# Sixteen memory key and value tiles: weight split at the head of each tile's work, row blocks turned one tile later

**Profiler page.** One profiled execution on the slowest core, in us unless ns is written; L12 is line 12 of the kernel. 1 busy time (PEld: TensorE's weight loads), 2 busy tenths in 40 slices (PEclk: granted clock), 3 DMA queues, 4 the chain that ended last, 5 costly groups with the idle time before them and its releaser, 6 DMA issues.

```text
span 3653.0 us, 54238 instructions
## 1 busy us (share of the span) xinstructions
PE 3336.0 (91%) x21206; PEld 3145.9 (86%) x21206; DVE 1423.0 (39%) x2108; ACT 1025.8 (28%) x1435; POOL 341.5 (9%) x255
## 2 busy tenths in 40 slices
PE   7986889798989999999899985897989899999997
PEld 5984459697989999999889964796979899999996
DVE  1465553615342222223503456846154422122226
ACT  2123451514231111111423335525141411111112
POOL 1675101000100000001100020020001000000001
PEclk9997999999999999999999997999999999999998
DMA  4675751316111111111122135323161111111112
GB/s 135 195 233 164 230 172 50 121 46 230 47 32 48 47 46 46 46 46 38 51 82 64 52 103 188 122 64 99 57 237 46 35 46 46 46 46 47 46 39 59
DMA packets 368678, 324.07 MB, mean 89 GB/s; under 512 B 19953, under 2 KB 309154, under 8 KB 368020
## 3 DMA queue, kind: packets, MB, share of 16 engines
q1 hardware_dynamic: 348463, 299.86, 26.5%
q10 hardware_dynamic: 19940, 21.96, 1.8%
q0 software_dynamic: 144, 0.52, 0.0%
HBM read 291.89 MB, written 30.74 MB: 88 GB/s over the span
## 4 chain that ended last, share of the span: by engine, by line
PE 78%; DVE 7%; issue 4%; ACT 3%; DMA 3%; POOL 2%; SPq 1%; ACTq 0%; DVEq 0%; POOLq 0%
PE ps L331 66%; POOL kpage L1128 2%; PE ps L1732 2%; PE ps L346 1%; PE ps L1468 1%; DVE spl_w L316 1%; PE ps L1710 1%; PE ps L1058 1%; PE ps L723 1%; PE ps L1078 1%; PE ps L1005 1%; PE ps L1221 1%; DVE x L1513 1%; ACT x L1527 1%; DMA vpage<-in_cache_fox_v 1%
## 5 line engine op out<-in xcount | busy, mean ns | idle before, releaser
L331 PE MATMUL ps<-xs,spl_w 128*128 128x344 f32 x12456 | 1987.5, 322 | 31.5 <-DVE spl_w L316 13.0
L331 PEld LDWEIGHTS ps<-xs,spl_w 128*128 128x128 f32 x12456 | 1981.6, 190 | 34.2 <-issue 19.2
L316 DVE TENSOR_TENSOR spl_w<-raw_w,spl_w 128x1024 fp32r<-128x1024 f32 x268 | 336.0, 1254 | 747.8 <-ACT spl_w L312 743.8
L331 PE MATMUL ps<-hs,spl_w 128*128 128x344 f32 x3168 | 500.6, 320 | 0.0
L331 PEld LDWEIGHTS ps<-hs,spl_w 128*128 128x128 f32 x3168 | 499.8, 188 | 0.0
L312 ACT CAST spl_w<-raw_w 128x1024 fp32r<-128x1024 f32 x268 | 279.5, 1043 | 352.0 <-PE ps L331 333.4
L1948 DVE TENSOR_TENSOR sum_x<-sq,ps 128x1032 f32<-128x1032 f32 x44 | 54.1, 1229 | 351.5 <-PE ps L331 351.5
L1932 ACT CAST hs<-sum_x 128x1032 f32 (+1 forms) x44 | 46.5, 1056 | 472.1 <-DVE sum_x L1948 472.1
L1452 POOL MEMSET sum_x<- 128x1032 f32 x6 | 5.8, 960 | 1717.8 <-DVE hs L1950 1438.1
L1128 POOL TENSOR_TENSOR kpage<-kpage,qb 128x1024 f32<-128x1024 f32 x64 | 157.6, 2488 | 78.4 <-DMA kpage<-in_cache_fox_k 78.1
L1436 ACT ACTIVATE sq<-x 128x1032 f32 (+1 forms) x48 | 51.3, 1068 | 394.4 <-DVE x L1418 223.7
(11 more groups left out here) (385 smaller groups left out, 2795.9 us busy)
## 6 DMA issues: line engine op xcount, KB each, us to landing
kpage<-in_cache_fox_k SPq DMA_DIRECT2D x128, 256.0 KB, 3.6
vpage<-in_cache_fox_v SPq DMA_DIRECT2D x128, 256.0 KB, 3.0
raw_w<-in_w_gate SPq DMA_DIRECT2D x44, 512.0 KB, 3.9
raw_w<-in_w_up SPq DMA_DIRECT2D x44, 512.0 KB, 3.8
mkv<-in_cache_mem_k SPq DMA_DIRECT2D x16, 1024.0 KB, 9.1
raw_w<-in_w_down SPq DMA_DIRECT2D x32, 512.0 KB, 3.6
raw_w<-in_w_in_cd SPq DMA_DIRECT2D x28, 512.0 KB, 3.8
spill_d<-acc ACTq DMA_DIRECT2D x16, 516.0 KB, 2.7
```

What stands on the lines that cost most here:

```text
L316: dve.tensor_tensor(spl_w[:, s, 1], raw_w[:, s], spl_w[:, s, 0].bitcast(F32), ALU.subtract).then_inc(lo_ready, 1)
L331: mm = pe.matmul(ps[:, 3 * s + t, 0:width], spl_w[:, s, a, k], part[:, k, width * t:width * (t + 1)], start=(k == 0 and step == 0), stop=( ...
```

**Starting point.**

- median of three runs: 3654.12 us (3652.75 to 3656.74)
- profiled execution: 3654.79 us, span 3653.0 us
- TensorE matmul busy: 3336.0 us, 91% of the span
- VectorE busy, ScalarE busy: 1423.0 us (39%), 1025.8 us (28%)
- memory products, 768 matmuls: 102.2 us busy, 28.7 us idle before them, most of it on VectorE's split (16.5 us)
- memory stage of the first layer: first product starts at 648.17 us, the query projection at 722.04 us
- memory stage of the second layer: first product starts at 2485.03 us, the query projection at 2558.79 us

**Task.**

```python
def _mem_kv(mem, wk, wv):
    b, m, _ = mem.shape                       # 1, 256, D_MODEL = 1024
    return (mem @ wk).reshape(b, m, MEM_HEADS, MEM_HD), (mem @ wv).reshape(b, m, MEM_HEADS, MEM_HD)

def reference(...):
    ...
    for i in range(DEPTH):                    # DEPTH = 2
        ...
        yp = _post(yp, mix_p, ln_mix_g[i], ln_mix_b[i])      # LayerNorm(alpha x + mixer)
        mk, mv = _mem_kv(mem_prompt, w_xk[i], w_xv[i])       # both are outputs too
        yp = _post(yp, _cross_attn(yp, mk, mv, w_xq[i], w_xo[i]), ln_x_g[i], ln_x_b[i])
        ...
```

**Modification.** All 16 tiles of a layer are unrolled into one sequence (before: loops of four pairs, for keys and for values). TensorE turns tile m-1 behind the product of tile m. ScalarE, once a tile's product is done, first splits the next weight of that slot, then copies the result out, and behind every even tile applies the norm's gain. VectorE's turn begins with the low part of that weight; then comes the norm's scale (even tile) or shift and low part (odd tile), and the copy of the previous tile's rows last. The amounts of computation and of data are as before.

```diff
--- before.py
+++ after.py
@@ -1586,68 +1586,69 @@
             for q, w in enumerate((wk, wv)):
                 loop(sp, 4, lambda i: load_pair(sp, g0 + 4 * q + i, w[:, :, ds(256 * i, P)], w[:, :, ds(256 * i + P, P)]))
+        N_MEM = 16
+
+        def mem_tile(L, m):
+            return m % 2, G0[f"mem{L}"] + m // 2
+
         def pe_memory(pe, L, ln):
             pe.wait_ge(sem("mem_lo"), 2 * (L + 1))
             pe.wait_ge(sem("ln_dve_step"), 2 * NB * (ln + 1))
-            g0 = G0[f"mem{L}"]
-            for q in range(2):
-                def body(i):
-                    g = g0 + 4 * q + i
-                    for s in range(2):
-                        product_tile(pe, s, g, mem_s, n=1, width=NMEM)
-                    for s in range(2):
-                        src = v_tmp[:, s]
-                        pe.wait_ge(set_free[s], g + 1)
-                        pe.wait_ge(sem("mem_rows"), 16 * L + 8 * q + 2 * i + s + 1)
-                        for a in range(2):
-                            mm = pe.transpose(ps[:, 6 + s, P * a:P * (a + 1)],
-                                              src[:, P * a:P * (a + 1)], ident[:])
-                        mm.then_inc(sem("mem_rowsT"), 1)
-                loop(pe, 4, body)
+
+            def turn(m):
+                s, g = mem_tile(L, m)
+                pe.wait_ge(set_free[s], g + 1)
+                pe.wait_ge(sem("mem_rows"), N_MEM * L + m + 1)
+                for a in range(2):
+                    mm = pe.transpose(ps[:, 6 + s, P * a:P * (a + 1)], v_tmp[:, s, P * a:P * (a + 1)], ident[:])
+                mm.then_inc(sem("mem_rowsT"), 1)
+
+            for m in range(N_MEM):
+                s, g = mem_tile(L, m)
+                product_tile(pe, s, g, mem_s, n=1, width=NMEM)
+                if m:
+                    turn(m - 1)
+            turn(N_MEM - 1)
         def act_memory(act, L, ln):
-            g0 = G0[f"mem{L}"]
-            for q in range(2):
-                def body(i):
-                    g = g0 + 4 * q + i
-                    for s in range(2):
-                        split_hi(act, 1 - s, g + s)
-                        act.wait_ge(tile_done, 2 * g + s + 1)
-                        act.wait_ge(sem("mem_rowsT"), 16 * L + 8 * q + 2 * i + s + 1)
-                        if q == 0:
-                            act.copy(chunk(mkT, 2 * i + s), ps[:, 3 * s, 0:NMEM]).then_inc(sem("mkT_ready"), 1)
-                        act.copy(v_tmp[:, s], ps[:, 3 * s, 0:NMEM]).then_inc(set_free[s], 1)
-                    act_norm_affine(act, ln, 4 * q + i)
-                loop(act, 4, body)
+            split_hi(act, 1, G0[f"mem{L}"])
+            for m in range(N_MEM):
+                s, g = mem_tile(L, m)
+                act.wait_ge(tile_done, 2 * g + s + 1)
+                if m < N_MEM - 1:
+                    split_hi(act, s, g + 1)
+                act.wait_ge(sem("mem_rowsT"), N_MEM * L + m + 1)
+                if m < DC:
+                    act.copy(mkT[:, m], ps[:, 3 * s, 0:NMEM]).then_inc(sem("mkT_ready"), 1)
+                act.copy(v_tmp[:, s], ps[:, 3 * s, 0:NMEM]).then_inc(set_free[s], 1)
+                if s == 0:
+                    act_norm_affine(act, ln, m // 2)
         def dve_memory(dve, L, ln):
-            g0 = G0[f"mem{L}"]
+
+            def rows(m):
+                dve.wait_ge(sem("mem_rowsT"), N_MEM * L + m + 3)
+                dst = (mk_nat if m < DC else mem_n[:])[:, :, P * (m % DC):P * (m % DC + 1)]
+                dve.tensor_copy(dst, ps[:, 6 + m % 2, 0:2 * P].rearrange("p (a n) -> p a n", a=2)).then_inc(sem("mem_rows"), 1)
+
             dve_norm_scale(dve, ln, 0)
             dve_norm_shift(dve, ln, 0)
-            for q in range(2):
-                def body(i, last=False):
-                    g = g0 + 4 * q + i
-                    split_lo(dve, 1, g)
-                    split_lo(dve, 0, g + 1)
-                    if not last:
-                        dve_norm_scale(dve, ln, 4 * q + i + 1)
-                        dve_norm_shift(dve, ln, 4 * q + i + 1)
-                    for s in range(2):
-                        m = 16 * L + 8 * q + 2 * i + s
-                        dve.wait_ge(sem("mem_rowsT"), m + 3)
-                        dst = (mk_nat if q == 0 else mem_n[:])[:, :, ds(P * (2 * i + s), P)]
-                        dve.tensor_copy(dst, ps[:, 6 + s, 0:2 * P].rearrange("p (a n) -> p a n", a=2)).then_inc(sem("mem_rows"), 1)
-                    dve_norm_lo(dve, ln, 4 * q + i)
-                if q == 0:
-                    loop(dve, 4, body)
+            split_lo(dve, 1, G0[f"mem{L}"])
+            for m in range(N_MEM):
+                s, g = mem_tile(L, m)
+                if m < N_MEM - 1:
+                    split_lo(dve, s, g + 1)
+                k = m // 2
+                if s == 0:
+                    if k + 1 < DC:
+                        dve_norm_scale(dve, ln, k + 1)
                 else:
-                    loop(dve, 3, body)
-                    body(3, last=True)
+                    if k + 1 < DC:
+                        dve_norm_shift(dve, ln, k + 1)
+                    dve_norm_lo(dve, ln, k)
+                if m:
+                    rows(m - 1)
+            rows(N_MEM - 1)
```

**Estimate beforehand.** No engine was full before; afterwards TensorE needs about 7.0 us a pair, VectorE about 6.9. Seven pairs' 11 to 13.5 us and the end's 2 were taken as 12 to 16 per layer, 24 to 32 together, likeliest 27: 3627 us, range 3618 to 3638.

**After the run.** The edit saved 0.99% of the run time.

| | before | after |
|---|---|---|
| median of four runs | 3655.43 us (3652.75 to 3658.40) | 3619.77 us (3616.57 to 3621.97) |
| ratio, with its 95% interval | | 0.9901 [0.9885, 0.9917] |
| profiled execution; span | 3654.79 us; 3653.0 us | 3620.3 us; 3618.5 us |
| memory products: idle before them, both layers | 28.7 us | 13.5 us |
| first layer's memory stage, first product to first query product | 73.87 us | 58.21 us |

The kernel became 35.7 us faster. 30.2 us of it are the two memory stages of the profiled executions: 73.87 - 58.21 + 73.76 - 59.22.

What follows compares the result with a forecast made beforehand.

Steps and rivals of the forecast that it cites:

- the prediction's first step: Memory stage: a slot's cast and subtraction (1.04 + 1.22 us) start when its product ends, some 3.9 us before TensorE needs them.
- a second, separate gain: Memory stage, turns: each comes one product after its row block's copy, ending a wait made by order; ScalarE's copy cost 0.76 us.
- The steady pair: Memory stage, pair of tiles: 7.0 to 7.4 us instead of 8.95; seven such pairs save 11 to 13.5 us per layer.
- nearly full: VectorE in a pair of tiles: two splits, three chunk passes and two short row copies make about 6.9 us.
- The first pair: Start of the memory stage: its 7.45 us of products hardly change.
- The end of the stage: Last chunk's low part, for which TensorE idles 3.44 us, moves from behind tile 15's copy to behind tile 14's; valued 2 us.
- The rival, colliding loads: Memory stage: both slots' loads overlap, landing in twice 3.8 us; about 3667 us; slower by over 0.2% given chance 0.02.
- A slot's ring: Memory stage, one weight slot: load, cast and subtraction, 3.8 + 1.04 + 1.22 = 6.1 us, fits within a pair.
- The total: Whole kernel: memory stages of both layers save 24 to 32 us, likeliest 27, giving 3627 us.

**Why the prediction held, and where its terms were off.**

- **The main cause.** The kernel became 35.7 us faster mainly because ScalarE's cast of the next weight no longer stands behind the norm's two gain passes (2.5 us), so that TensorE hardly waits for the subtraction that follows the cast. That was the prediction's first step, and it held. With the cast alone put back behind copies and norm the changed kernel took 3656.44 us instead of 3619.77, no better than before. Part of this loss is a lower granted clock rather than waiting: in the first layer the 24 products of four tiles took about 4.6 us instead of 3.1, some 6 of the 17 us that its stage lost. With the cast moved ahead of the norm in the kernel before (loops written out, turns in pairs as ever) the two stages, each from its first memory product to the first query product, together took 124.74 us; with the loops written out alone they took 141.90, in the original 147.63, in the changed kernel 117.43. So along this path 5.7 us of the 30.2 us come from writing out the loops, which the prediction does not name, and 17.2 us from the cast's place together with VectorE's low part of the chunk, which moved behind the subtraction with it, since it waits for the norm too (ahead of the subtraction it held TensorE up by 0.25 us of the 1.38 us that it waited in a pair). The last 7.3 us come from the rest: the later turns, the cast ahead of the copies too, VectorE's new order and the earlier end of the norm, which no run separates along this path. The Trainium skill (PSUM — Partial Sum Buffer, Engine vs sequencer instructions) says that ScalarE and VectorE take their queues strictly in order; the traces agree, as a cast that was due stood idle behind the norm's passes, 1.24 us each, and started only when they ended.

- **The later turns are needed, but by the new order rather than by the old.** The prediction counted the wait of a pair's second turn for its copied row block (0.76 us) as a second, separate gain. With the turns put back in pairs the changed kernel took 3659.98 us, its two stages 161.07 us: the cast now stands ahead of the copy that a turn needs, and the second turn of a pair waited 2.42 us. Where the copy came first and the cast second, turns in pairs waited only 0.52 us. In the steady pairs the later turn lets the cast go ahead of the copy without a wait of TensorE's turns; with the late cast it brought nothing (with both splits last the two stages took 147.04 us, against 141.90 with written-out loops and turns in pairs).

- **The steady pair: right.** Forecast 7.0 to 7.4 us; from the third to the fifteenth tile's product, six pairs, it took 41.73 / 6 = 6.95 us in the first layer, where TensorE was busy for 95% of the stretch. VectorE was forecast nearly full, and it was, at 91%. But the subtraction at the head of VectorE's work was no part of the gain: with it put last the kernel took 3613.93 us and the stages 114.30 us.

- **The first pair: a gain left out.** The prediction said that it hardly changes, and its products did not (7.45 and 7.48 us). But from the first to the third tile's product it went from 9.04 to 7.46 us in the first layer and from 8.84 to 7.38 us in the second, since the third tile had waited there for both turns, the second of which waited 0.76 us for its copy. With the loops alone written out the first layer's took 8.41 us, so 0.6 of the 1.6 us are the loops'.

- **The end of the stage: the term that was mis-sized.** Valued at 2 us in each layer, beside the steady pairs. From the last tile's product to the first query product it took 7.63 us before in both layers and 5.86 and 6.93 us changed: it gave 1.77 us in the first layer and only 0.70 us in the second. (From the fifteenth tile on the gain is 2.95 and 1.86 us; the difference, 1.2 us in each layer, is the last pair's wait for its split weight.) The last chunk's gain does move behind the fifteenth tile. What was not foreseen is that a cast at the head of ScalarE's work lets a late load hold up the copies behind it. The second layer's end, from the changed kernel's timeline:

```profile
2518.17 1.05 ACT L312 CAST spl_w<-raw_w 128x1024 fp32r<-128x1024 f32 x1 [2.77 <-DMA raw_w<-in_w_xq]
...
2522.08 0.69 PE L1603 MATMUL ps<-ident,qx 128*128 128x128 f32 x2 [2.10 <-ACT qx L1623]
```

  ScalarE waited 2.77 us for the first query weight ahead of work that was ready, and TensorE's last turn 2.10 us for ScalarE. In the first layer the same two waits were 1.68 and 1.20 us.

- **The rival, colliding loads: it did not come.** The prediction's way to a slower kernel was that the quicker rhythm makes the weight loads overlap and land in twice the time. Landing rose from 3.8 to 4.0 us only, at 152 instead of 124 GB/s in the six pairs. A slot's ring (load, cast and subtraction, one behind the other), forecast at 6.1 us, does come close to the pair: ScalarE's casts waited up to 2.2 us for loads in the first layer's steady stretch, and two subtractions of one slot there stand 6.65 us apart (674.86 to 681.51 us), with a pair at 6.95. TensorE feels little of it: the product behind a cast that had waited 2.12 us waited 0.21 us.

- **The total.** Forecast 3627 us, measured 3619.77: 35.7 us against 27. The stages gave 15.66 and 14.54 us, 30.2 us in all, inside the forecast's 24 to 32: the first pairs gave 3 us that were not counted, the ends some 1.5 us less than counted. About 5 us more lie outside the memory stages; they were no part of the forecast, and no run explains them. The parts outside sum to 3494 to 3506 us over the eight profiled kernels (before, changed and six variants), 3505 us before and 3501 us changed, and single executions of the kernel before range from 3646.0 to 3664.5 us. In each of the seven kernels whose stage is written out, the median fell by 2.0 to 9.7 us more, or rose by that much less, than its stages account for, which speaks against chance in one execution but does not show a cause. The state-space heads of the second layer took 55.8 us in the profile of before and 52.6 to 53.2 us in all seven others, with the same code; but counted from the first score product ahead of them, that part took 96.1 us before, 93.4 us changed and 92.4 to 97.0 us in the six others, so it does not follow the change. Where the 5 us come from stays open.

**What to carry to other kernels.**

When one engine serves two chains of work, put what the bottleneck waits for ahead of what has slack, and look at the whole chain behind it: here a 1.04 us cast behind 2.5 us of norm passes. The smallest such move, the cast ahead of the norm but still behind the copies, needed no change on TensorE, only VectorE's low part moved with it, and with the loops written out it brought the kernel to 3629.94 us. If the cast goes ahead of the copies too, what then slips behind (the copy that a turn needs) must get slack of its own, as the turn did by coming one tile later: without the later turn the kernel took 3659.98 us, and the later turn with a late cast 3656.44 or 3649.67 us, hardly better than before or no better. Not every reordering of such a change earns its place: try each engine's order alone, as the subtraction at the head of VectorE's work brought nothing.

**What the runs showed of the hardware that was not expected.**

Waits of TensorE that recur in every pair can cost more than their length. With turns in pairs behind an early cast TensorE stood idle 2.42 us a pair in the key half, the granted clock of the six pairs was 0.83, between the two levels of 1.2 and 2.4 GHz, and 48 products took 7.32 us; with the cast ahead of the norm and the copy ahead of the cast, turns waiting 0.52 us, the clock was 1.00 and the same 48 products took 6.00 us. With the cast last, a tile's 24 products took 4.64 us behind a wait of 1.92 us, at a granted clock of 0.63 while they ran (682.72 to 687.33 us), against 3.10 to 3.15 us in the six pairs of the changed kernel and the one before, where the clock was 1.00 throughout. The length of one wait does not decide it: in the same kernel the products behind waits of 1.80 and 1.91 us (at 674.35 and 700.66 us) took 3.14 us at 1.00. And the kernel before, which stood idle about as long in each pair but in shorter pieces (1.07 to 1.25 us for the split, 0.39 to 0.76 us for the copy), kept 1.00. The longer products are part of why the three variants with the lower clock (turns in pairs again, cast last, both splits last) came out longer than had been expected from their waits. The Trainium skill (TensorE: Matmul & The Clock Gate, Part 1) says that the clock is gated to half by how busy the engine has been recently; these traces agree, with 0.63 and 0.83 in stretches behind such waits.
